# Hybrid DeltaNet and window-attention encoder layer on 8 cores: the gate and query projections use their weight tiles unsplit, in two column tiles

## Chip, cores and metric

The kernel runs on 8 NeuronCores of one Trainium2 chip. The metric is the device time in microseconds (us) of the slowest core. Each core computes 64 of the 512 token rows; every core reads all weights itself and nothing is exchanged between cores.

## What is computed

Only the parts that the change touches, and what consumes them:

```python
n = rmsnorm(h, norm_mix_g[l])                 # h: (1, 512, 2048), float32
proj = n @ w_in[l]
qkv_dn, z_dn, b_f, b_b, a_f, a_b, q_sw, k_sw, v_sw = split_proj(proj)
...
y_dn = bidir_gated_deltanet(...)              # ends with rmsnorm(o, norm_g) * silu(z)
y_sw = window_gqa(q_sw, k_sw, v_sw, attn_sink[l], bias_win)
h = h + concat([y_dn, y_sw]) @ w_out[l]
h = h + memory_cross_attn(rmsnorm(h), rmsnorm(mem), w_q_mem, w_kv_mem, w_o_mem)
f = rmsnorm(h, norm_ffn_g[l])
h = h + (silu(f @ w_gate) * (f @ w_up)) @ w_down
return rmsnorm(h, norm_final_g)
```

z and q_sw are 1024 features each (8 heads of 128), out of 2048 inputs: 16 weight tiles of 128 x 1024 each, the 32 tiles of the title. A core needs both for its own 64 rows only.

## The kernel before

**Order of the work.** The DeltaNet heads (H = 8) go through a software pipeline of stages i = 0 to 8 of 24 slots each. `events(i)` lists a stage's events in order, and every engine walks the same list and does its own part of each event, in order. Stage i holds: the scan over the chunks of head i - 1 (events u, sn, r: one of them per slot, slots 0 to 21), the preparation of head i (tap 1 to 4 in slots 1 to 4, silu in 5, decay in 7, sq in 8, kn in 9, tr in 10, kq in 11, tt in 12, then y and xt in turn in slots 13 to 22), and fills, the weight tiles that TensorE works off in between. Up to stage 6 the fills are the q, k and v tiles of the next head ("dn"). In stage 7 they are the 16 z tiles (slots 0 to 15) and q tiles 0 to 7 (slots 16 to 23), in stage 8 q tiles 8 to 15 (slots 0 to 7) and from slot 9 the local attention's key and value tiles ("skv", `KV_SLOTS`, two events to a tile). After stage 8 `own_events()` follows: the memory keys and values ("m", tiles `N_MKV`), the end of the scan, the local attention ("qt" turns its query), then the output projection, the memory attention and the FFN.

**Scan chain.** In one scan step TensorE does u, ScalarE copies the result with a scale (nb, L883), TensorE does sn, VectorE updates St (L1072 or L1074, then L1081 or L1084), TensorE does r, VectorE makes zb (L1060) for the next u. Each hop is one slot apart, so a weight tile stands between any two of them on TensorE.

**Weight tiles, split.** A tile is loaded by SP's queue (`w_load`, L512) into one of 6 raw slots. ScalarE rounds it to the one-pass format (w_hi, L530), VectorE makes the remainder (w_lo = raw - w_hi, L536), both in rings of R_W = 3; x is kept as such a pair too (xq, with high and low part of the 64 rows side by side as 128 stationary columns). `ahead(n)` in both engines runs the splits LEAD = 2 tiles ahead. A raw slot is loaded again once its last tile's w_lo is made (semaphore lo_done). A z or q tile is then four matmuls in `pass_own` (L546, L547), 128 stationary columns by 512 moving ones: two banks of 512 features, w_hi and w_lo each. High and low rows are added at the end: z is copied with its row scale to `zq` (event zev, L895, two ACTIVATEs), folded by two matmuls against 0/1 matrices into "even heads in rows 0 to 63, odd heads in rows 64 to 127" (event qout, L760 and L761), and goes through silu (L901). q is copied in the same buffer (L905) afterwards and folded head by head at qt (L1368).

**Weight tiles, whole.** From the output projection on, tiles are used unsplit (`w_whole`, `pass_halves`, L557): the float32 tile is the moving operand, two matmuls of 64 stationary columns each take the tile's left and right 512 columns, into rows 0 to 63 and rows 64 to 127 of one bank. The trace shows each of these float32 matmuls as two instructions, so four to a tile.

**Other parts in the way.** Stage 8 also makes xs, the pair of the 320-row window's x for skv, from xs_raw: events xs in slots 0 to 7, 2 x L887 on ScalarE and 2 x L1090 on VectorE each. SP's queue has, after the 16 q tiles, bias (128 x 1280) and wmask (128 x 320), skv tiles 0 to 3, the memory tokens mem_raw (2 x 1 MB, waits for xs), skv tiles 4 to 7 and the memory's tiles. More raw slots come up later, when buffers fall free: after skv, and after "y_tr" in `own_events`.

## Time and profile before

| what | value |
|---|---|
| median of 3 runs | 1105.71 us (1104.77 to 1126.45) |
| profiled execution, time | 1112.08 us |
| its slowest core, span | 1110.3 us (cores: 1096.6 to 1110.3) |
| busy share in the span | PE 85%, PEld 52%, DVE 37%, ACT 27%, POOL 12% |
| chain that ended last | PE 48%, DMA 30%, DVE 9%, ACT 8%, issue 3% |
| read from memory | 230.95 MB, 208 GB/s over the span |

PE is TensorE's matmuls, PEld its weight loads, DVE VectorE, ACT ScalarE, POOL GpSimd, SP SyncE. The page's 40 slices show the DMA engines at 1 to 2 tenths while the heads are worked off, 7 to 8 tenths from 416 us on, and 9 tenths from 610 us to the end. PEclk is the granted TensorE clock as a part of 2.4 GHz.

### The profile page before, as it was taken

What the parts mean: (1) busy time and instruction counts of PE and PEld (TensorE: products, weight loads), DVE (VectorE), ACT (ScalarE), POOL (GpSimd) and SP (SyncE); (2) the same over time, 40 slices, a digit from 0 to 9 for tenths busy, and PEclk for the clock granted to TensorE, in tenths of its full rate; (3) what the DMA queues carried; (4) which work ended last, traced back from release to release, by engine and by line L of the source; (5) the groups of instructions that cost most, each with busy time, mean ns of one, the idle gap of its engine ahead of it and who ended that gap; (6) DMA issues with size and microseconds to landing.
All of it is one profiled execution on the core that took longest, in us unless ns stands there. A gap on an engine that the chain in (4) does not pass through costs nothing.

```text
span 1110.3 us, 15816 instructions; the slowest of 8 cores (1096.6 to 1110.3 us)
## 1 busy us (share of the span) xinstructions
...
## 2 busy tenths in 40 slices
...
DMA packets 67112, 232.51 MB, mean 209 GB/s; under 512 B 9312, under 2 KB 9568, under 8 KB 66016
## 3 DMA queue, kind: packets, MB, share of 16 engines
...
q8 instruction: 50, 0.82, 0.3%
...
HBM read 230.95 MB, written 0.52 MB: 208 GB/s over the span
## 4 chain that ended last, share of the span: by engine, by line
PE 48%; DMA 30%; DVE 9%; ACT 8%; issue 3%; SPq 1%; ACTq 0%
DMA w_more<-w_down 12%; PE ps L557 10%; DMA w_more<-w_up 6%; PE ps L565 6%; PE ps L627 6%; DMA w_more<-w_g 5%; PE ps L568 5%; PE ps L566 5%; DMA w_raw<-w_up 3%; DVE w_lo L536 2%; ACT w_hi L530 2%; DMA w_raw<-w_down 2%; PE ps L735 1%; DVE kT L1025 1%; PE ps L729 1%
## 5 line engine op out<-in xcount | busy, mean ns | idle before, releaser
L557 PE MATMUL ps<-w_more,n 128*64 128x512 f32 x592 | 160.1, 651 | 38.7 <-DMA w_more<-w_up 22.6
L536 DVE TENSOR_TENSOR w_lo<-w_raw,w_hi 128x768 fp32r<-128x768 f32 (+1 forms) x113 | 126.8, 1122 | 105.8 <-ACT w_hi L530 105.5
L565 PE MATMUL ps<-xhl,w_hi 128*128 128x512 f32 x256 | 123.3, 482 | 17.5 <-DVE w_lo L536 17.3
L530 ACT ACTIVATE w_hi<-w_raw 128x768 fp32r<-128x768 f32 (+1 forms) x113 | 105.0, 933 | 84.2 <-PE ps L592 57.0
L557 PEld LDWEIGHTS ps<-w_more,n 128*64 128x64 f32 x592 | 36.8, 143 | 152.9 <-DMA w_more<-w_up 62.1
L557 PE MATMUL ps<-w_more,hid 128*64 128x512 f32 x304 | 83.3, 636 | 34.2 <-DMA w_more<-w_down 33.8
L566 PE MATMUL ps<-xhl,w_hi 128*128 128x512 f32 x256 | 106.4, 416 | 0.0
L568 PE MATMUL ps<-xhl,w_lo 128*128 128x512 f32 x256 | 106.3, 415 | 0.0
L1681 DVE TENSOR_SCALAR usb<-ps,st 128x512 f32<-128x512 f32 x11 | 8.3, 751 | 196.3 <-PE ps L557 196.3
L1591 ACT ACTIVATE gT<-ps 128x256 f32<-128x256 f32 x11 | 4.2, 384 | 282.3 <-PE ps L1475 282.3
L565 PEld LDWEIGHTS ps<-xhl,w_hi 128*128 128x128 f32 x256 | 52.0, 203 | 34.0 <-issue 22.5
L557 PEld LDWEIGHTS ps<-w_more,hid 128*64 128x64 f32 x304 | 16.4, 138 | 99.6 <-DMA w_more<-w_down 80.8
L1686 DVE TENSOR_TENSOR hid<-gT,ps 128x256 f32<-128x256 f32 x11 | 4.6, 422 | 162.6 <-ACT gT L1591 162.6
L568 PEld LDWEIGHTS ps<-xhl,w_lo 128*128 128x128 f32 x256 | 52.2, 204 | 11.7
L566 PEld LDWEIGHTS ps<-xhl,w_hi 128*128 128x128 f32 x256 | 52.7, 206 | 4.3
L557 PE MATMUL ps<-w_raw,n 128*64 128x512 f32 x144 | 39.5, 649 | 8.6 <-DMA w_raw<-w_up 5.6
L883 ACT ACTIVATE nb<-ps,beta 64x128 f32<-64x128 f32 x56 | 20.3, 363 | 90.9 <-PE ps L729 90.5
L729 PE MATMUL ps<-zb,Z 64*64 64x128 f32 x128 | 27.9, 300 | 17.0 <-DVE zb L1065 9.0
L546 PE MATMUL ps<-w_hi,xq 128*128 128x512 f32 x64 | 32.9, 513 | 1.5 <-DVE w_lo L536 1.4
L627 PE MATMUL ps<-T,A 64*64 64x64 f32 x720 | 32.4, 228 | 0.9 <-DVE T L1054 0.9
L592 PE MATMUL ps<-xq,w_lo 128*128 128x68 f32 x128 | 32.7, 256 | 0.0
L735 PE MATMUL ps<-nb,kd 128*128 128x128 f32 x112 | 25.8, 314 | 7.6 <-ACT nb L883 7.6
...
## 6 DMA issues: line engine op xcount, KB each, us to landing
w_more<-w_down SPq DMA_DIRECT2D x76, 512.0 KB, 18.7
w_more<-w_up SPq DMA_DIRECT2D x73, 512.0 KB, 18.9
w_more<-w_g SPq DMA_DIRECT2D x70, 512.0 KB, 19.3
...
w_more<-w_out SPq DMA_DIRECT2D x26, 512.0 KB, 10.8
w_raw<-w_g SPq DMA_DIRECT2D x18, 512.0 KB, 19.0
w_raw<-w_z SPq DMA_DIRECT2D x16, 512.0 KB, 4.8
w_raw<-w_q SPq DMA_DIRECT2D x16, 512.0 KB, 4.6
```

What stands on the lines that cost most here:

```text
L530: act.activation(w_hi[:, n % R_W, 0:wide(n)], raw_tile(n), ACT.Copy).then_inc(S("hi_done"), 1)
L536: dve.tensor_tensor(w_lo[:, n % R_W, 0:wide(n)], raw_tile(n), w_hi[:, n % R_W, 0:wide(n)].bitcast(F32), ALU.subtract).then_inc(S("lo_done" ...
L546: pe.matmul(ps[bank][:, :], x_own, parts[0][:, c0:c0 + 512], start=start, stop=False)
L557: ins = pe.matmul(ps[bank][half_rows[half], :], x_half, w[:, half * 512:(half + 1) * 512], start=start, stop=stop)
L565: pe.matmul(o, wh, h_, start=start and clears, stop=False, skip_group_check=skip)
L566: pe.matmul(o, wh, l_, start=False, stop=False, skip_group_check=skip)
L568: ins = pe.matmul(o, wl, h_, start=False, stop=stop, skip_group_check=skip)
L592: ins = pe.matmul(ps[2][:, 0:BW], parts[1][:, 0:DH], xq[:, k, 0:BW], start=False, stop=sp_, skip_group_check=True)
L627: return eight(bank, lambda o, c, half, rows: pe.matmul(o, left[rows, c, :], right[rows, c, :], start=True, stop=True))
L729: pe.matmul(ps[7][rows, P:2 * P], Z_of(hp)[rows, e // 2, :], B["zb"][rows, e % 2, :], start=True, stop=True)\
L735: pe.matmul(ps[7][:, 2 * P:3 * P], B["kd"][:, hp, e // 2, :], B["nb"][:, e % 2, :], start=True, stop=True)\
L883: act.activation(dst, ps[7][rows, P:2 * P], ACT.Copy, scale=B["beta"][rows, e // 2, h:h + 1]).then_inc(S("new"), 1)
```

## The change

z and q tiles join those that are used whole. The moving operand is the raw float32 tile, and the stationary one is `xo32`, a float32 copy of the own 64 rows of gained x, which GpSimd makes once near the start. With `by_parity` the two halves of a tile are not its left and right 512 columns but its even and odd heads, so that z comes out of one bank in the arrangement that its gate has; silu (with the row scale) is applied straight from the bank in stage 7, slot 16, and the folding matmuls are gone. q comes out in the same way into bank 2, is copied once (`q_rows`, event qev in stage 8, slot 8), and is turned by 4 transposes at qt. Splits run over `SPLIT` only, which leaves z and q out. The first two skv tiles are split by a new event kva in stage 8, slot 5. A raw slot that held a z or q tile is loaded again when TensorE has used the tile (mm_done). The xs events move from stage 8, slots 0 to 7, to stage 7, slots 12 to 19, and skv goes one event per slot from slot 8.

```diff
+SPLIT = [*range(N_Z), *range(N_SKV, N_OUT)]
+NTH = {n: i for i, n in enumerate(SPLIT)}
...
-KV_SLOTS = list(range(9, 24)) + [23]
+KV_SLOTS = list(range(8, 24))
...
+            if 12 <= s < 20:
+                out.append(("xs", s - 12))
         if i == H:
             if s < 8:
-                out += [("xs", s), ("q", 8 + s)]
+                out.append(("q", 8 + s))
+            if s == 5:
+                out.append(("kva", 0))
             if s == 8:
-                out.append(("qout", 0))
+                out.append(("qev", 0))
...
     def w_load(sp, n, src):
         _, last = RING[n]
-        if last >= N_OUT:
+        if last in NTH:
+            sp.wait_ge(S("lo_done"), NTH[last] + 1)
+        elif last >= 0:
             sp.wait_ge(S("mm_done"), last + 1)
-        elif last >= 0:
-            sp.wait_ge(S("lo_done"), last + 1)
...
+        sides = w.rearrange("p (j two d) -> p two j d", two=2, d=DH) if by_parity else w.rearrange("p (two n) -> p two n", two=2)
         for half, x_half in enumerate((x_left, x_right)):
-            ins = pe.matmul(ps[bank][half_rows[half], :], x_half, w[:, half * 512:(half + 1) * 512], start=start, stop=stop)
+            ins = pe.matmul(ps[bank][half_rows[half], :], x_half, sides[:, half], start=start, stop=stop)
...
-                    parts = w_parts(pe, n)
-                    pass_own(pe, parts, 0, b0, x_own(e), e == 0, e == KD - 1)
-                    pass_own(pe, parts, 512, b0 + 1, x_own(e), e == 0, e == KD - 1).then_inc(S("mm_done"), 1)
+                    w = w_whole(pe, (N_Z if kind == "z" else N_Q) + e)
+                    pass_halves(pe, w, 1 if kind == "z" else 2, xo32[:, e, :], xo32[:, e, :], e == 0, e == KD - 1,
+                                by_parity=True)
...
-                elif kind == "z":
-                    ahead(N_Z + e + LEAD)
+                elif kind == "kva":
+                    ahead(N_SKV + 1)
                 elif kind == "zev":
                     act.wait_ge(*once("rs_col"))
                     act.wait_ge(S("mm_done"), N_Q)
-                    for b in range(2):
-                        act.activation(XS["zq"][:, b * 512:(b + 1) * 512], ps[1 + b][:, :], ACT.Copy, scale=B["rs_o"][:, 0:1])\
-                            .then_inc(S("zq_ev"), 1)
...
+                    act.activation(zs[:, :, :].rearrange("p j d -> p (j d)"), ps[1][:, :], ACT.Silu, scale=B["rs_o"][:, 0:1])\
+                        .then_inc(once("zs_done")[0], 1)
                     nc.scalar.preload_act_table_set(LN_EXP)
+                elif kind == "qev":
                     act.wait_ge(S("mm_done"), N_SKV)
...
+                    act.activation(XS["q_rows"][:, :], ps[2][:, :], ACT.Copy, scale=B["rs_o"][:, 0:1]).then_inc(once("q_ev")[0], 1)
...
+        pool.tensor_copy(xo32[:, :, :], xg[:, :, mid]).then_inc(once("xo32")[0], 1)
...
-                for h in range(H):
-                    ins = pe.matmul(ps[6][:, h * OWN:(h + 1) * OWN], XS["zq"][:, h * DH:(h + 1) * DH], ii, start=True, stop=True)
+                for j in range(PAIRS):
+                    ins = pe.transpose(ps[6][:, j * P:(j + 1) * P], XS["q_rows"][:, j * DH:(j + 1) * DH], ident)
```

**ScalarE, stage 8, slots 4 to 8.** Before, with w_hi the splits (of q14, q15, skv tile 0 and 1), xs the window's x, E the decays, zs the gate and zq the query's copies:

```order
L887 ACTIVATE xs<-xs_raw,prm 128x320 [waits x_in1] x2
L530 ACTIVATE w_hi<-w_raw 128x1024 [waits mm_done,w_in14]
L887 ACTIVATE xs<-xs_raw,prm 128x320 [waits x_in1] x2
L530 ACTIVATE w_hi<-w_raw 128x1024 [waits mm_done,w_in15]
L883 ACTIVATE nb<-ps,beta 64x128 [waits u]
L887 ACTIVATE xs<-xs_raw,prm 128x320 [waits x_in1] x2
L530 ACTIVATE w_hi<-w_raw 128x1024 [waits mm_done,w_in0]
L834 ACTIVATE E<-ps 128x256 [waits at,es,decay]
L887 ACTIVATE xs<-xs_raw,prm 128x320 [waits x_in1] x2
L530 ACTIVATE w_hi<-w_raw 128x1024 [waits mm_done,w_in1]
L901 ACT_TABLE_LOAD
L901 ACTIVATE zs<-ps 128x512 [waits tensor_once]
```

And now, from the last scan copies ahead of kva:

```order
L882 ACTIVATE nb<-ps,beta 64x128 [waits u] x2
L541 ACTIVATE w_hi<-w_raw 128x1024 [waits mm_done,w_in0]
L541 ACTIVATE w_hi<-w_raw 128x1024 [waits mm_done,w_in1]
L882 ACTIVATE nb<-ps,beta 64x128 [waits u]
L833 ACTIVATE E<-ps 128x256 [waits at,es,decay]
L898 ACTIVATE q_rows<-ps,rs_o 128x512 [waits mm_done]
```

The xs rows and the splits of q are gone; the splits of skv tiles 0 and 1 stand together ahead of the third scan copy, and the gate's silu with its table load is no longer here.

**ScalarE, stage 7, slots 12 to 19, now.** xs is the window's x, zs the gate, newf the last scan copy of the head:

```order
L886 ACTIVATE xs<-xs_raw,prm 128x320 [waits x_in0] x6
L882 ACTIVATE nb<-ps,beta 64x128 [waits u]
L886 ACTIVATE xs<-xs_raw,prm 128x320 [waits x_in0] x2
L893 ACT_TABLE_LOAD [waits mm_done]
L893 ACTIVATE zs<-ps,rs_o 128x512 [waits vector_once]
L895 ACT_TABLE_LOAD
L886 ACTIVATE xs<-xs_raw,prm 128x320 [waits x_in1] x4
L882 ACTIVATE nb<-ps,beta 64x128 [waits u]
```

Before, ScalarE had here one w_hi per slot and the two copies of z; now it has the xs pairs, the silu and two table loads.

**TensorE, stage 8, slots 6 to 8.** Before, with L729, L735 and L720 the scan's u, sn and r, L627 the decays, L546 and L547 the q tile and L760 the folding of z:

```order
L735 MATMUL ps<-nb,kd 128x128 [waits new]
L627 MATMUL ps<-cst,cg 64x64 [waits yev,cg]
L627 MATMUL ps<-cst,cg 64x64 x7
L546 MATMUL ps<-w_hi,xq 128x512 [waits lo_done]
L547 MATMUL ps<-w_lo,xq 128x512
L546 MATMUL ps<-w_hi,xq 128x512
L547 MATMUL ps<-w_lo,xq 128x512
L720 MATMUL ps<-St,kT 128x128 [waits s]
L760 MATMUL ps<-zq,cst 128x512 [waits vector_once,zq_ev]
```

Now (xo_119 is xo32, L566 the matmul of `pass_halves`, L574 the first of skv):

```order
L744 MATMUL ps<-nb,kd 128x128 [waits new]
L636 MATMUL ps<-cst,cg 64x64 [waits yev,cg]
L636 MATMUL ps<-cst,cg 64x64 x7
L566 MATMUL ps<-w_raw,xo_119 64x512 [waits w_in15]
L566 MATMUL ps<-w_raw,xo_119 64x512
L729 MATMUL ps<-St,kT 128x128 [waits s]
L574 MATMUL ps<-xs,w_hi 128x320 [waits scalar_once,lo_done,xs_lo]
```

The tile waits for its load instead of its split; sn and the decays stand ahead of the last q tile as before, and skv follows r directly.

## Rows read from the trace of the kernel before

**Rows 1.** Windows by stretch: us, then busy (x count) PE, PEld, DVE, ACT, POOL; PEclk; DMA share; GB/s

```profile
422.40:458.90 36.50, 27.11 (x135) 18.27 (x135) 26.77 (x48) 21.05 (x34) 8.50 (x20) 0.77 0.88 273
458.90:484.90 26.00, 25.64 (x314) 19.70 (x312) 22.84 (x39) 15.86 (x20) 0.73 (x1) 1.00 0.72 223
484.90:512.10 27.20, 18.53 (x72) 11.95 (x73) 21.55 (x35) 21.28 (x35) 1.50 (x2) 0.81 0.68 209
512.10:560.50 48.40, 48.38 (x541) 45.56 (x542) 21.10 (x37) 11.06 (x15) 11.01 (x13) 0.96 0.40 129
608.00:760.00 152.00, 144.57 (x636) 68.37 (x636) 23.31 (x49) 26.68 (x69) 0.00 (x0) 0.82 0.98 322
760.00:1110.30 350.30, 254.89 (x1026) 65.01 (x1022) 13.80 (x23) 13.56 (x26) 0.00 (x0) 0.97 0.98 322
```

**Rows 2.** Timeline of TensorE, stages 7 and 8: start, us, then [idle before <-releaser]

```profile
441.54 0.79 PE L546 MATMUL ps<-w_hi,xq 128*128 128x512 f32 x1
...
454.18 0.63 PE L682 MATMUL ps<-cst,kT 128*128 128x128 f32 x4 [1.22 <-DVE qown L1033]
...
460.04 0.32 PE L627 MATMUL ps<-cst,Z 64*64 64x64 f32 x2
...
482.79 0.50 PE L546 MATMUL ps<-w_hi,xq 128*128 128x512 f32 x1
...
483.82 0.39 PE L546 MATMUL ps<-w_hi,xq 128*128 128x512 f32 x1
...
486.68 0.40 PE L729 MATMUL ps<-zb,Z 64*64 64x128 f32 x2 [1.78 <-DVE zb L1065]
487.01 0.50 PE L546 MATMUL ps<-w_hi,xq 128*128 128x512 f32 x1
...
506.49 0.38 PE L720 MATMUL ps<-St,kT 128*128 128x128 f32 x2
...
512.12 0.39 PE L565 MATMUL ps<-xs,w_hi 128*128 128x320 f32 x1 [2.58 <-ACT zq L905]
```

**Rows 3.** Timeline of TensorE, whole tiles in the FFN: one alone, four in a row

```profile
846.04 1.08 PE L557 MATMUL ps<-w_more,n 128*64 128x512 f32 x4 [0.53 <-DMA w_more<-w_up]
...
904.97 3.74 PE L557 MATMUL ps<-w_more,n 128*64 128x512 f32 x16
```

**Rows 4.** Timeline of VectorE, stage 7, slots 4 and 9

```profile
439.39 1.22 DVE L536 TENSOR_TENSOR w_lo<-w_raw,w_hi 128x1024 fp32r<-128x1024 f32 x1
...
453.21 0.68 DVE L1032 TENSOR_TENSOR kT<-kT,sqb 128x512 f32<-128x512 f32 x1
```

**Rows 5.** Timeline of ScalarE, stage 7, slots 5 to 8, and stage 8, slot 8

```profile
442.93 1.06 ACT L530 ACTIVATE w_hi<-w_raw 128x1024 fp32r<-128x1024 f32 x1
...
450.99 1.04 ACT L530 ACTIVATE w_hi<-w_raw 128x1024 fp32r<-128x1024 f32 x1
...
507.40 1.28 ACT L901 ACT_TABLE_LOAD   x1
508.69 0.60 ACT L901 ACTIVATE zs<-ps 128x512 f32<-128x512 f32 x1
```

**Rows 6.** DMA issues of 400 to 520 us: KB each, median us from issue to landing

```profile
w_raw<-w_q SPq DMA_DIRECT2D x16, 512.0 KB, 4.6
...
w_raw<-w_skv SPq DMA_DIRECT2D x8, 512.0 KB, 7.6
```

**Rows 7.** Timelines of GpSimd, VectorE and TensorE, the start

```profile
10.97 0.95 POOL L1125 MEMSET ATf<- 128x1024 f32 x1
12.00 2.00 POOL L1126 TENSOR_TENSOR xo_raw<-xo_raw 128x1088 f32<-128x1088 f32 x1
...
38.32 2.04 DVE L536 TENSOR_TENSOR w_lo<-w_raw,w_hi 128x768 fp32r<-128x768 f32 x1
...
17.27 0.76 PE L565 MATMUL ps<-xhl,w_hi 128*128 128x512 f32 x1 [17.27 <-DVE w_lo L536]
```

**Rows 8.** Timelines of TensorE: the query's folding, and four transposes

```profile
603.19 1.89 PE L1368 MATMUL ps<-cst,zq 128*128 128x64 f32 x16
...
704.38 0.75 PE L1241 MATMUL ps<-cst,h 128*128 128x128 f32 x4
```

More of the change, by code:

```diff
@@ L125 @@
 RING = ring_plan()
+SPLIT = [*range(N_Z), *range(N_SKV, N_OUT)]
+NTH = {n: i for i, n in enumerate(SPLIT)}
 SLOTS_MORE = sum(GROWTH.values())
 ONCE = {
-    "tensor_once": ["gates_mm", "gates_tr", "gsum_mm", "rs_tr", "z_mm", "m_sum", "qt", "y_tr", "sy_tr", "m_col", "qmt", "mpt",
+    "tensor_once": ["gates_mm", "gates_tr", "gsum_mm", "rs_tr", "m_sum", "qt", "y_tr", "sy_tr", "m_col", "qmt", "mpt",
                     "mo", "om_tr"],
+    "scalar_once": ["zs_done", "q_ev"],
+    "gpsimd_once": ["xo32"],
     "vector_once": ["eps_done", "wgl_done", "xo_sum", "gfs", "gsel", "g_done", "rs_w", "rs_col", "ks", "y_dn", "m_colev", "mk", "m_inv"],
@@ L412, in build @@
     })
-    assert end_mm <= offset_of["zq"] and MT <= TS
+    assert end_mm <= offset_of["q_rows"] and MT <= TS
     (B, end_dn) = place(at_dn, {
@@ L436, in build @@
     })
+    (XO, _) = place(end_dn + 4 * (24 + 8 * PAIRS), {"xo32": ([P, KD, OWN], F32)})
+    xo32 = XO["xo32"]
     x_raw, x_sq, wg, wghl, x_acc, xo_raw, xg, xo_acc = START.values()
@@ L520, in __call__ @@
         def __call__(self, upto):
-            while self.n <= min(upto, N_OUT - 1):
+            while self.n < len(SPLIT) and SPLIT[self.n] <= upto:
                 self.step(self.n)
@@ L525, in hi_step, with step @@
     def hi_step(act):
-        def step(n):
+        def step(i):
+            n = SPLIT[i]
             act.wait_ge(*landed(n))
-            if n >= R_W:
-                act.wait_ge(S("mm_done"), n - R_W + 1)
-            act.activation(w_hi[:, n % R_W, 0:wide(n)], raw_tile(n), ACT.Copy).then_inc(S("hi_done"), 1)
+            if i >= R_W:
+                act.wait_ge(S("mm_done"), SPLIT[i - R_W] + 1)
+            act.activation(w_hi[:, i % R_W, 0:wide(n)], raw_tile(n), ACT.Copy).then_inc(S("hi_done"), 1)
         return Ahead(step)
     def lo_step(dve):
-        def step(n):
-            dve.wait_ge(S("hi_done"), n + 1)
-            dve.tensor_tensor(w_lo[:, n % R_W, 0:wide(n)], raw_tile(n), w_hi[:, n % R_W, 0:wide(n)].bitcast(F32),
+        def step(i):
+            n = SPLIT[i]
+            dve.wait_ge(S("hi_done"), i + 1)
+            dve.tensor_tensor(w_lo[:, i % R_W, 0:wide(n)], raw_tile(n), w_hi[:, i % R_W, 0:wide(n)].bitcast(F32),
                               ALU.subtract).then_inc(S("lo_done"), 1)
@@ L540, in w_parts @@
     def w_parts(pe, n):
-        pe.wait_ge(S("lo_done"), n + 1)
-        return w_hi[:, n % R_W, 0:wide(n)], w_lo[:, n % R_W, 0:wide(n)]
-    def pass_own(pe, parts, c0, bank, x_own, start, stop):
-        pe.matmul(ps[bank][:, :], x_own, parts[0][:, c0:c0 + 512], start=start, stop=False)
-        return pe.matmul(ps[bank][:, :], x_own, parts[1][:, c0:c0 + 512], start=False, stop=stop)
+        i = NTH[n]
+        pe.wait_ge(S("lo_done"), i + 1)
+        return w_hi[:, i % R_W, 0:wide(n)], w_lo[:, i % R_W, 0:wide(n)]
     def w_whole(pe, n):
@@ L754, in tensor_dn @@
                     ins.then_inc(once("rs_tr")[0], 1)
-                elif kind == "qout":
-                    pe.wait_ge(S("zq_ev"), 2)
-                    pe.wait_ge(*once("rs_col"))
-                    zq = XS["zq"][:, :].rearrange("p (j two d) -> p j two d", two=2, d=DH)
-                    pe.matmul(ps[0][:, :], ii_even, zq[:, :, 0, :], start=True, stop=False)
-                    pe.matmul(ps[0][:, :], ii_odd, zq[:, :, 1, :], start=False, stop=True).then_inc(once("z_mm")[0], 1)
                 elif kind == "skv":
@@ L1106, in vector_dn @@
                     ins.then_inc(once("rs_w")[0], 1)
-                elif kind == "z":
-                    ahead(N_Z + e + LEAD)
                 elif kind == "zout":
@@ L1114, in vector_dn @@
                     dve.tensor_copy(B["rs_o"][:, 0:1], ps[0][:, 0:1]).then_inc(once("rs_col")[0], 1)
-                elif kind == "q":
-                    ahead(N_Q + e + LEAD)
+                elif kind == "kva":
+                    ahead(N_SKV + 1)
                 elif kind == "skv":
```

26 lines of the change are left out of this document (7 added, 19 removed).

## The prediction

> **What bounds the kernel now.** I read the windows by stretch first, then the timelines of TensorE, VectorE and ScalarE in stages 7 and 8, then the landing times. From 608 us to the end the DMA engines are 98% busy at 322 GB/s [rows 1]: that part, 502 us, is a fixed number of bytes at a fixed rate. It can start earlier, since what opens it (more raw slots, freed by skv and by y_tr) hangs on TensorE, but it cannot get shorter. So the change is worth what it moves the start of that part, and the place to look is 422 to 608 us.
>
> There TensorE is the bound only in part. In 422.4 to 458.9 (stage 7 up to slot 11) it is busy 27.1 of 36.5 us, in 484.9 to 512.1 (stage 8 up to the first skv matmul) 18.5 of 27.2, while VectorE and ScalarE are busy for 21 to 27 us in each. In between, slots 12 to 23, it is busy 25.6 of 26.0, and in skv 48.4 of 48.4 [rows 1]. So there are two loose stretches, where the scan chain waits behind splits, and two tight ones.
>
> **The change, step by step.** Durations are of the profiled execution, 1112.08 us, whose slowest core spans 1110.3; that is 6.4 us above the median of 1105.71. I take the difference from both.
>
> *Stage 7, slots 0 to 10.* The transposes of slot 10 start at 454.18, after a wait [rows 2]. Three kinds of work disappear from the chain ahead of them. Four w_lo stand between the taps of slots 1 to 4 on VectorE, 1.22 us each with the last at 439.39 [rows 4]: 4.9. ScalarE's w_hi at 442.93, 1.06, stands between the silu and the scan copy on which the decays wait [rows 5]: 1.1. Between the norm's ScalarE work and kn at 453.21 [rows 4] there is a w_hi at 450.99 [rows 5] and its w_lo: 2.2. Together 8.2. What the chain consists of afterwards is the taps, silu and norm themselves. Bounds: if something else is late next, only the taps' share, 5; if every wait of the stretch goes too (36.5 less 27.1 us), 9.4. I take 8.2, as the three places are each on the chain.
>
> *Stage 7, slots 11 to 23.* tt starts at 460.04 [rows 2], paced by GpSimd, whose input comes 8.2 earlier as well. From here TensorE is the bound. A split tile takes 1.03 us from start to start (482.79 to 483.82) [rows 2]. A whole one takes 1.08 alone and 3.74 for four, so 0.89 for each further one [rows 3]: 0.14 less, for 12 tiles 1.7. The xs pairs put on VectorE and ScalarE here about what the splits take off. New is slot 16: a table load of 1.28, silu 0.60 and, by the order, a second load [rows 5] make 3.2 us, where the z copies took 1.3. ScalarE's two xs follow, and VectorE, in order, waits for them with zb and Yt behind; TensorE's work of slots 16 and 17 covers 4.4 us of that, so I charge 1.2. Below nothing is excluded, since nothing leaves slot 16; above it is 3.2, the whole block. The activation table switch has a price in the Trainium skill too: "ScalarE: Activation LUTs", What ACT_TABLE_LOAD costs, gives 1.28 us and 1.38 of drain for each switch. Here the silu starts at 508.69, where the load of 507.40 ends [rows 5], so the row shows no drain behind the load; by the page the sum would be 2.8 us smaller.
>
> *Stage 6.* Its last slots lose the splits of z tiles 0 and 1; TensorE is busy nearly all the time there: 0.5, between 0 and 2.3 (a w_hi and a w_lo).
>
> TensorE is then through with stage 7 at 484.9 - (8.2 + 1.7 - 1.2 + 0.5) = 475.7, 9.2 earlier.
>
> *Stage 8, the first wait.* u of slot 0 waits 1.78 us for zb, which stands behind splits [rows 2]. Now it stands behind nothing that the two tiles ahead don't cover: 1.8, between 0 and 1.8.
>
> *Stage 8, slots 0 to 8.* Before, 486.68 to 512.12, 25.4 us [rows 2]. Counting from u of slot 0: a slot is now a scan step, 0.33 (486.68 to 487.01) [rows 2], and a tile, 0.89, 1.2 together; q14 would end at 8.5. But kva stands on ScalarE ahead of the scan copy of slot 6, and it waits for skv tiles 0 and 1 to land. Their slots are freed by q10 and q11, at 3.7 and 4.9, behind bias and wmask in SP's queue; so they are issued at 3.9 and 5.1. With the 7.6 us to landing that w_skv has [rows 6], tile 1 is there at 12.7, split on ScalarE at 13.8, and the scan copy is made at 14.2. Behind it wait, on TensorE, sn, the decays and q15: 0.4, 1.1 and, after a pause of over 5 us at the lower clock, 1.6 (at 441.54 a matmul of a tile takes 0.79 where 487.01 takes 0.50 [rows 2]). Then r, and the copy of q, 0.7: skv starts at 18.0. That is 25.4 - 18.0 = 7.4 gained, less 0.3 for u of slot 9, which now comes after the first skv event: 7.1. In it are the gate's folding, silu and two table loads (507.4 to 510.6), which are on the chain now and leave it. Bounds by landing: 4.6 as w_q has it [rows 6], 3 us more gained; as much later than 7.6 as 4.6 is earlier, 3 us less.
>
> *skv and after.* The same matmuls on a TensorE that is never idle, 48.4 us, moved as a whole. SP's queue sends mem_raw (2 MB, 6.5 us at 322 GB/s) ahead of skv tile 4, which isn't wanted for four more slots of 3 us: nothing. At qt 16 matmuls, 1.89, become 4 transposes, 0.75 [rows 8]: 1.1 on a TensorE that runs through there.
>
> *Start.* GpSimd's copy of 1024 elements per row costs between 0.95 (a memset of 1024) and 2.0 (1088 elements, two inputs) [rows 7], after 14.2 us, in a pause. VectorE's remainder and w_lo ahead of the first matmul at 17.27 fall in it, and w_lo takes 2.04 instead of 0.95 where GpSimd works beside it, as at 38.32 [rows 7]: between 0 and 0.9, I take 0.4 lost. "SBUF — State Buffer", Who interferes with whom, in the Trainium skill states that a VectorE instruction with two SBUF inputs contends with a GpSimd one that reads SBUF. The row at 38.32 agrees; if VectorE stood still for the whole copy, it would be the 0.9, and the sum 0.5 smaller.
>
> Sum: 9.2 + 1.8 + 7.1 + 1.1 - 0.4 = 18.8 us. 1112.1 - 18.8 = 1093.3 for this execution, 1105.7 - 18.8 = **1086.9** for the median.
>
> **Rivals.**
>
> *kva waits for nothing (chance 0.20).* If the skv tiles land in 4.6 us or the last q tiles come slower, so that the loads are no longer late, stage 8 up to skv takes 9 slots of 1.2, 1.1 of decays and 0.9 of copy, some 13 us instead of 18: 1082. For it speaks that w_q's median landing is 4.6. Against it speaks that the q tiles of stage 8 ask for 0.52 MB every 1.2 us, above the 322 GB/s at which the engines are full [rows 1], with bias and wmask (0.8 MB) ahead.
>
> *Less comes off stage 7 (0.20).* A ring slot is freed by TensorE's use of a z tile and not by its split, so the loads come later; and TensorE, with more pauses up to slot 10, has the lower clock for longer (PEclk is 0.77 there already [rows 1]), so its links of the chain cost more. With 5 instead of 8.2 in the first stretch and 4 us more of landing time in stage 8: 1105.7 - 11.6 = 1094.
>
> *The two column tiles don't overlap (0.04).* The moving operand is now read with a step, by heads. If it made the pairs run one after the other, a tile would be 1.8, 0.8 more than a split one, on the 12 tiles of the tight stretch 9.4, against a gain of 1.7: 1105.7 - 18.8 + 11.1 = 1098. Against it: the whole tiles of the FFN overlap, 4 instructions of some 0.64 in 1.08 [rows 3], and the step changes neither rows nor columns of the array.
>
> *Slower: the clock stays low in the tight stretches (0.04).* Slots 11 to 23 run at PEclk 1.00 and skv at 0.96 [rows 1]. If the thinner work up to slot 11 left TensorE at 1.2 GHz through slots 12 to 23, a matmul of 0.50 would take 0.79 and the 26 us some 41: 15 more; the same over the first 10 us of skv, 6 more: 1086.9 + 21 = 1108. It decides from about 30 us of tight work at the lower level. Against it: PEclk is 0.77 up to 458.9 us and 1.00 right behind, as soon as the work is dense [rows 1].
>
> *Not what it says:* that the splits weren't bounding anything, and the time stays within 3 us (0.03).
>
> **How the numbers follow.** The forecast's case, 0.49, reaches from 1083.5 to 1091. Range 1079 to 1096: below it takes in the first rival with the 9.4 of stage 7, above it the second; the cases outside hold about 0.15. About 2% is what a measurement of this kernel can tell from no change; that is 22.1 us, 1083.6. Faster by more: the first rival and the forecast's lowest edge, 0.25. Slower by over 2%: 0.02. Within: 0.73.
>
> **What would show it.** VectorE's w_lo and ScalarE's w_hi on w_raw gone between 422 and the first skv split; the slot 10 transposes at 446 us, not 454; a wait of TensorE's u of slot 18 for zb, about 1 us; in stage 8 a wait of sn in slot 7 of some 5 us for the scan copy, with ScalarE's w_hi waiting for the DMA of skv; skv's first matmul at 494, and the last part still at 98% DMA. It is wrong if skv starts at 494 and the end doesn't follow, which would mean that the last part isn't bytes at a rate; if the tiles of stage 7 wait for DMA; or if a tile takes over 1.1 us at full clock.

## The result, and the profile after

The kernel after takes 1089.62 us (median of 4 runs, 1089.17 to 1094.38), the kernel before 1105.32 beside it. The ratio is 0.9858, with an interval of 0.9833 to 0.9883: 15.7 us less, where 18.8 were forecast. A difference under 2% is counted as the same here; that there is one is clear, since the interval leaves out 1. A second measurement on another chip (the first run of the experiments) gives 1091.51 against 1105.87, ratio 0.9867 [0.9846, 0.9888].

In some executions the cores of one die, or of both, run at a lower granted clock and the time is over 1.5% longer; the ratios, and every figure below that is called counted, leave these out. Since the time is that of the slowest of 8 cores, two finer measures are used below beside it. One is the median over the counted spans of all cores, on the chip of the second measurement: 1101.35 us before (88 spans), 1086.55 after (48 spans), 14.8 less. The other is a table of stretches, read on each of the 8 cores from TensorE's timeline and averaged. For it the kernel before was profiled once more.

The page of the changed kernel, span, busy shares and chain:

```profile
span 1092.6 us, 15684 instructions; the slowest of 8 cores (1081.9 to 1092.6 us)
PE 917.5 (84%) x6340; PEld 537.1 (49%) x6340; DVE 372.3 (34%) x772; ACT 265.6 (24%) x508; POOL 127.0 (12%) x225
PE 45%; DMA 32%; DVE 11%; ACT 8%; issue 3%; SPq 0%; POOL 0%; ACTq 0%
```

The windows by stretch, cut at the same places of the program as in [rows 1] (stage 7 to slot 11; the rest of stage 7; stage 8 to the first skv matmul; skv; two parts of the tail), same columns:

```profile
413.20:441.00 27.80, 22.97 (x132) 9.83 (x132) 13.02 (x37) 9.98 (x22) 5.53 (x19) 0.88 0.90 285
441.00:467.00 26.00, 25.24 (x315) 13.23 (x314) 16.89 (x43) 12.54 (x24) 0.90 (x2) 1.00 0.82 264
467.00:488.90 21.90, 14.37 (x68) 5.37 (x67) 5.32 (x11) 4.50 (x8) 1.34 (x2) 0.79 0.98 316
488.90:537.30 48.40, 48.37 (x537) 44.98 (x538) 20.89 (x38) 10.71 (x15) 8.24 (x9) 0.96 0.36 124
588.00:740.00 152.00, 144.63 (x635) 69.46 (x635) 23.31 (x49) 26.72 (x69) 0.00 (x0) 0.81 0.97 315
740.00:1092.60 352.60, 250.87 (x1026) 63.22 (x1022) 13.78 (x23) 13.56 (x26) 0.00 (x0) 0.99 0.98 323
```

Against [rows 1]: the first stretch went from 36.5 to 27.8 us, with VectorE busy 13 us instead of 27 and the clock at 0.88 instead of 0.77. The second is as long as before. The third went from 27.2 to 21.9 only, and its DMA engines, at 0.68 before, are now full (0.98). Skv and the tail are what they were.

TensorE's timeline, the rows that answer to [rows 2] (transposes of slot 10; tt; two tiles in a row of slots; u of slot 18; u of slot 0 in stage 8; then to the first skv matmul, L574):

```profile
438.14 0.63 PE L691 MATMUL ps<-cst,kT 128*128 128x128 f32 x4
439.14 0.69 PE L697 MATMUL ps<-kT 128*64 128x64 f32 x16
442.16 0.33 PE L636 MATMUL ps<-cst,Z 64*64 64x64 f32 x2
451.86 1.08 PE L566 MATMUL ps<-w_raw,xo 128*64 128x512 f32 x4
452.87 0.49 PE L729 MATMUL ps<-St,kT 128*128 128x128 f32 x2
455.74 0.43 PE L738 MATMUL ps<-zb,Z 64*64 64x128 f32 x2 [0.76 <-DVE zb L1052]
467.01 0.43 PE L738 MATMUL ps<-zb,Z 64*64 64x128 f32 x2
475.82 1.08 PE L566 MATMUL ps<-w_raw,xo 128*64 128x512 f32 x4
484.19 0.79 PE L744 MATMUL ps<-nb,kd 128*128 128x128 f32 x2 [7.29 <-ACT nb L882]
484.92 1.12 PE L636 MATMUL ps<-cst,cg 64*64 64x64 f32 x16
485.96 1.97 PE L566 MATMUL ps<-w_raw,xo 128*64 128x512 f32 x4
487.87 0.80 PE L729 MATMUL ps<-St,kT 128*128 128x128 f32 x2
488.93 0.60 PE L574 MATMUL ps<-xs,w_hi 128*128 128x320 f32 x1 [0.26 <-ACT q_rows L898]
```

A tile that stands alone takes 1.01 us to the next start (451.86 to 452.87). The 1.78 us wait of u is gone at 467.01. In its place stands one of 7.29 us in sn, and behind it the decays and q15 run at the lower clock.

ScalarE's timeline: the gate's silu between its table loads, then stage 8:

```profile
450.52 1.28 ACT L893 ACT_TABLE_LOAD   x1
451.82 0.69 ACT L893 ACTIVATE zs<-ps,rs_o 128x512 f32<-128x512 f32 x1
452.52 1.28 ACT L895 ACT_TABLE_LOAD   x1
481.40 1.06 ACT L541 ACTIVATE w_hi<-w_raw 128x1024 fp32r<-128x1024 f32 x1 [9.33 <-DMA w_raw<-w_skv]
482.69 1.06 ACT L541 ACTIVATE w_hi<-w_raw 128x1024 fp32r<-128x1024 f32 x1 [0.24 <-DMA w_raw<-w_skv]
483.78 0.36 ACT L882 ACTIVATE nb<-ps,beta 64x128 f32<-64x128 f32 x1
```

SP's queue (start, us of the row's issues), and, from the DMA view of 410 to 500 us, the median landing time, which answers to [rows 6]:

```profile
470.30 0.47 SPq L1721 DMA_DIRECT2D bias<-bias  x1
471.63 4.26 SPq L522 DMA_DIRECT2D w_raw<-w_skv  x4
475.95 1.44 SPq L1727 DMA_DIRECT2D mem_raw<-mem  x2
...
w_raw<-w_skv SPq DMA_DIRECT2D x8, 512.0 KB, 9.8
```

Skv tile 0 is issued at 471.63 and split at 481.40. TensorE's u of slot 6 is through at 475.82, where q14 starts behind it, but the scan copy nb stands behind the two splits and starts at 483.78. The chain of work that ended last, followed through this stretch, goes over the landing of skv tile 1 (start, us, what):

```profile
472.72 9.95 DMA w_raw<-w_skv
```

The stretches in the mean over 8 cores, in us. "After" is the mean of its two profiles.

| stretch | before (its second profile) | after | less | forecast |
|---|---|---|---|---|
| start to the first matmul | 17.64 | 18.38 | -0.7 | -0.4 |
| first z tile, from the span's start | 415.4 | 415.5 | -0.1 | +0.1 |
| z0 to the transposes of slot 10 | 30.39 | 21.64 | 8.8 | 8.2 |
| transposes to tt | 5.48 | 4.02 | 1.5 | 0 |
| tt to u of slot 0, stage 8 | 26.56 | 25.04 | 1.5 | 0.5 + 1.8 |
| u of slot 0 to skv | 25.49 | 22.32 | 3.2 | 7.1 |
| skv to y_tr | 94.3 | 94.3 | 0 | 1.1 |
| y_tr to the end | 503.4 | 503.7 | -0.4 | 0 |

The forecast of the second row is the start's -0.4 and the 0.5 us that stage 6 was to gain.

### The profile page after: what moved, and what is told of

It is laid out like the page before. It is cut to its first block, busy times and chain, and to the rows that moved or that the text cites. A ratio compares the mean times of both kernels' runs of the same rounds, so it can differ in the third digit from the quotient of the medians.

```text
span 1092.6 us, 15684 instructions; the slowest of 8 cores (1081.9 to 1092.6 us)
## 1 busy us (share of the span) xinstructions
PE 917.5 (84%) x6340; PEld 537.1 (49%) x6340; DVE 372.3 (34%) x772; ACT 265.6 (24%) x508; POOL 127.0 (12%) x225
## 4 chain that ended last, share of the span: by engine, by line
PE 45%; DMA 32%; DVE 11%; ACT 8%; issue 3%; SPq 0%; POOL 0%; ACTq 0%
PE ps L566 11%; DMA w_more<-w_g 10%; DMA w_more<-w_down 9%; DMA w_more<-w_up 7%; PE ps L636 6%; PE ps L574 5%; PE ps L577 4%; PE ps L575 4%; DMA w_raw<-w_up 4%; DVE w_lo L548 2%; DVE kT L1017 2%; DMA w_raw<-w_g 2%; DVE vT L1017 2%; ACT w_hi L541 1%; PE ps L744 1%
## 5 line engine op out<-in xcount | busy, mean ns | idle before, releaser
L566 PE MATMUL ps<-w_more,n 128*64 128x512 f32 x592 | 153.6, 618 | 45.4 <-DMA w_more<-w_up 27.0
L574 PE MATMUL ps<-xhl,w_hi 128*128 128x512 f32 x256 | 118.7, 464 | 21.2 <-DVE w_lo L548 20.6
L548 DVE TENSOR_TENSOR w_lo<-w_raw,w_hi 128x768 fp32r<-128x768 f32 (+1 forms) x81 | 88.3, 1091 | 91.5 <-ACT w_hi L541 91.1
L566 PEld LDWEIGHTS ps<-w_more,n 128*64 128x64 f32 x592 | 33.9, 137 | 156.3 <-DMA w_more<-w_up 68.8
L566 PE MATMUL ps<-w_more,hid 128*64 128x512 f32 x304 | 80.4, 614 | 33.5 <-DMA w_more<-w_down 33.1
L575 PE MATMUL ps<-xhl,w_hi 128*128 128x512 f32 x256 | 102.6, 401 | 0.0
L577 PE MATMUL ps<-xhl,w_lo 128*128 128x512 f32 x256 | 102.5, 400 | 0.0
L541 ACT ACTIVATE w_hi<-w_raw 128x768 fp32r<-128x768 f32 (+1 forms) x81 | 71.6, 885 | 81.4 <-PE ps L601 51.3
L574 PEld LDWEIGHTS ps<-xhl,w_hi 128*128 128x128 f32 x256 | 49.3, 193 | 36.9 <-issue 25.2
L566 PEld LDWEIGHTS ps<-w_more,hid 128*64 128x64 f32 x304 | 16.0, 135 | 96.9 <-DMA w_more<-w_down 79.8
L577 PEld LDWEIGHTS ps<-xhl,w_lo 128*128 128x128 f32 x256 | 49.2, 192 | 11.6
L575 PEld LDWEIGHTS ps<-xhl,w_hi 128*128 128x128 f32 x256 | 49.6, 194 | 4.3
L566 PE MATMUL ps<-w_raw,n 128*64 128x512 f32 x144 | 39.2, 651 | 9.4 <-DMA w_raw<-w_up 5.5
L744 PE MATMUL ps<-nb,kd 128*128 128x128 f32 x112 | 26.0, 315 | 17.0 <-ACT nb L882 16.9
L566 PE MATMUL ps<-w_raw,xo 128*64 128x512 f32 x128 | 36.1, 645 | 0.0
L744 PEld LDWEIGHTS ps<-nb,kd 128*128 128x128 f32 x112 | 18.3, 195 | 29.1 <-ACT nb L882 18.8
```

Of the source, the lines that this page charges most:

```text
L541: act.activation(w_hi[:, i % R_W, 0:wide(n)], raw_tile(n), ACT.Copy).then_inc(S("hi_done"), 1)
L548: dve.tensor_tensor(w_lo[:, i % R_W, 0:wide(n)], raw_tile(n), w_hi[:, i % R_W, 0:wide(n)].bitcast(F32), ALU.subtract).then_inc(S("lo_done" ...
L566: ins = pe.matmul(ps[bank][half_rows[half], :], x_half, sides[:, half], start=start, stop=stop)
L574: pe.matmul(o, wh, h_, start=start and clears, stop=False, skip_group_check=skip)
L575: pe.matmul(o, wh, l_, start=False, stop=False, skip_group_check=skip)
L577: ins = pe.matmul(o, wl, h_, start=False, stop=stop, skip_group_check=skip)
```

## Experiments

The first four rows ran on one chip, beside a kernel before of 1105.87 us (counted 1105.70, cores 1101.35), the next two on one with 1106.34 (1106.32, 1101.90), the last two on one with 1102.96 (1102.96, 1098.80). "Time" is the median of all runs, "counted" that of the counted ones, "cores" the median over their cores' spans. Three more executions were profiled and not timed against before: the kernel before and four w_lo put back on the second chip, mem_raw later on the third.

| run | time | counted | ratio to before [95%] | cores | cores, less than before on its chip |
|---|---|---|---|---|---|
| changed kernel again | 1091.51 | 1091.51 | 0.9867 [0.9846, 0.9888] | 1086.55 | 14.8 |
| kva late | 1087.90 | 1087.90 | 0.9852 [0.9823, 0.9882] | 1082.10 | 19.3 |
| skv first | 1088.37 | 1087.73 | 0.9836 [0.9813, 0.9859] | 1083.45 | 17.9 |
| the three of stage 8 | 1087.40 | 1085.39 | 0.9839 [0.9796, 0.9882] | 1079.40 | 22.0 |
| splits put back, results not used | 1106.07 | 1103.12 | 0.9993 [0.9963, 1.0024] | 1098.80 | 3.1 |
| silu in slot 21 | 1090.42 | 1090.42 | 0.9858 [0.9839, 0.9876] | 1085.00 | 16.9 |
| xs back in stage 8 | 1088.06 | 1088.06 | 0.9856 [0.9838, 0.9875] | 1082.45 | 16.4 |
| best | 1081.11 | 1077.97 | 0.9783 [0.9754, 0.9813] | 1072.70 | 26.1 |

### The yardstick, and the kernel before once more

> The changed kernel itself, once more, as the yardstick for the three runs beside it: 1089.6 us again within 1. It also tests the reading of the tail. In the profiled executions of both kernels, y_tr to the end took 501.8 us in the mean over the cores before (cores entering it between 596.6 and 608.0 us) and 503.8 after (between 579.5 and 587.6). Theory 'the cores share the bandwidth of the memory, so the closer together they enter, the longer each takes': again 503 to 505 with a spread of entry of 8 us. Rival 'chance of one execution': a mean anywhere between 501 and 505, without regard to the spread.

> The kernel before itself, profiled once more. Two things in the comparison hang on its one profiled execution, in which some cores had a mean clock of 0.92 to 0.95: the tail of 501.8 us from y_tr to the end (503.0 to 503.8 in three of the four executions of the changed kernel and its variants), and the start of the z tiles at 413.6 us on the cores least held up (414 to 416 in those four). Theory 'the change costs 2 us in the tail': the tail is 501 to 502 again. Rival 'the tail varies by 2 us from one execution to another': it is 503 to 504 here. For the start: z0 at 413.5 to 414 on the fastest cores if the copy of the own rows on GpSimd costs 1 us, else at 414.5 to 416.

Measured: 1091.51 us, tail 503.75 with a spread of entry of 5.4 us. The kernel before has a tail of 503.4 in its second profile. So the 501.8 of its first one was that execution's, and the tail shows no cost of the change. "The closer together, the longer" falls too: over the variants below, spreads of 3.6, 10.1 and 11.6 us go with tails of 503.0, 502.1 and 503.6, in no order. Three variants (mem_raw later, xs back, the best) ran where the kernel before takes 1102.96 us, and have tails of 500.3 to 500.9: a chip differs from the next by more than the tail does within one. As to the start, the first matmul comes 0.74 us later, and z0, the first z tile, comes at 415.4 before and 415.5 after, so that of the 0.74 us next to nothing is seen there. The earliest cores have 412.2 and 414.1 before, 412.4 and 414.6 after, which fits neither of the two expectations.

### Does the wait for skv's landing hold stage 8 up?

```diff
-            if s == 5:
+            if s == 7:
                 out.append(("kva", 0))
```

> The split of skv tiles 0 and 1 (event kva) stands in slot 7 of stage 8 instead of slot 5, behind the scan copy of slot 6 and the decays on ScalarE. Theory A 'ScalarE waits in order for the landing of skv's tiles, and the scan copy, sn, the decays and the last q tile pile up behind it': with them out of the way, skv starts as soon as tile 0 is split; u of slot 0 to skv goes from 21.9 us to 18.2, TensorE's 7.3 us wait in sn is gone, and the time falls by 3 to 4 us against the changed kernel. Rival B 'the landing alone sets skv's start, what is behind it is small': under 1 us.

Measured: u of slot 0 to skv 18.5 us, 3.8 less than 22.3; time 3.6 us below the changed kernel on the same chip, cores 4.5. TensorE's waits of this stretch (core 5):

```profile
475.80 0.68 PE L636 MATMUL ps<-cst,cg 64*64 64x64 f32 x16
484.01 0.60 PE L574 MATMUL ps<-xs,w_hi 128*128 128x320 f32 x1 [6.11 <-ACT q_rows L898]
```

The decays are done at 476 us at full clock, not at 486; TensorE now stands idle in one piece, ahead of skv, for the splits and the copy of q behind them. Theory A holds, with its 3.7 us.

### What sets the landing?

The order in SP's queue:

```diff
+        for n in range(2):
+            w_load(sp, N_SKV + n, a["w_skv"][n])
         sp.wait_ge(S("kn"), H)
         sp.dma_start(bias[:, :, :], a["bias"]).then_inc(S("bias_in"), 16)
         sp.dma_start(wmask[:, :], a["wmask"]).then_inc(S("bias_in"), 16)
-        for n in range(4):
+        for n in range(2, 4):
             w_load(sp, N_SKV + n, a["w_skv"][n])
```

> SP's queue issues skv tiles 0 and 1 ahead of bias and wmask instead of behind them; nothing else. Theory A 'the DMA engines are full in stage 8 and a transfer lands when the bytes ahead of it are through': 0.82 MB fewer ahead of skv tile 0 at 318 GB/s are 2.6 us; skv lands and starts 2.6 us earlier, 1087.0 us. Rival B 'the landing is bound by the freeing of the ring slots (q10 and q11) and by a latency of its own': skv tile 0 lands under 1 us earlier and the time stays within 1 us of the changed kernel.

Measured: 19.65 us to skv, 2.7 less; counted time 3.8 us less, cores 3.1. Tile 0 is issued at 472.77 (core 5) and split 7.25 us later, not 9.8:

```profile
480.02 1.06 ACT L541 ACTIVATE w_hi<-w_raw 128x1024 fp32r<-128x1024 f32 x1 [6.53 <-DMA w_raw<-w_skv]
```

The other side, what is issued behind: mem_raw after skv tiles 4 and 5.

```diff
             w_load(sp, N_SKV + n, a["w_skv"][n])
+        for n in range(4, 6):
+            w_load(sp, N_SKV + n, a["w_skv"][n])
         sp.wait_ge(S("xs_lo"), KD)
...
-        for n in range(4, KD // 2):
+        for n in range(6, KD // 2):
```

> The memory tokens' two transfers (2 MB), issued 0.2 us behind skv tile 3 in the changed kernel, are issued behind skv tiles 4 and 5 instead. It asks why skv's tiles land 9.8 us after their issue where 7.6 was assumed. Theory 'all transfers that are under way share the 16 engines, so 2 MB issued behind skv tiles 0 and 1 slow these down': skv tile 1 lands 1 to 2 us earlier, and u of slot 0 to skv falls from 22.3 us (mean over the cores of two executions) to 20.5 or 21. Rival 'a transfer waits only for what was issued ahead of it': 22.3 within 0.4.

Measured: 22.1 us, the same within 0.2. Tile 0 is issued at 473.21 (core 5), and its split again starts 9.96 us later:

```profile
483.17 1.06 ACT L541 ACTIVATE w_hi<-w_raw 128x1024 fp32r<-128x1024 f32 x1 [9.41 <-DMA w_raw<-w_skv]
```

So a transfer waits for the bytes issued ahead of it and not for those behind: 0.82 MB ahead of it are 2.5 us, 2 MB behind it nothing. The Trainium skill, "DMA: Bandwidth & Descriptors", HWDGE ordering, states that on each DMA engine descriptors are consumed in ring order, and these two runs agree. The landing time can then be added up: the q tiles in flight have a median landing of 5.1 us here, and bias, wmask and the tile itself are 1.34 MB, 4.2 us at 318 GB/s; together 9.3, where 9.8 was measured.

> Both edits together (kva in slot 7, skv tiles 0 and 1 ahead of bias and wmask), and the memory tokens' 2 MB issued behind skv tiles 4 and 5. Theory 'stage 8 waits for the landing and for what piles up behind it': both add, skv starts 14 to 16 us after u of slot 0 instead of 21.9, the bound being 9 slots of 1.43 us and the copy of q; the time is 6 to 7 us below the changed kernel, about 1083. Rival 'the gain is taken back in the tail, where 162 MB go at 322 GB/s and the slowest core waits for bytes': skv starts earlier by as much, the time falls by 4 us at most.

Measured with all three edits: 15.3 us to skv, 7.0 less, a little more than the first two together (3.8 + 2.7). The cores end 7.15 us earlier; their tail is 503.6, so the rival's reason falls. The counted time is 6.1 us lower (1085.39), as the theory had it. The interval of the ratio is wide, 0.9796 to 0.9882, so whether this variant is 2% faster than before stays undecided: in two of the five counted runs a pair of cores with a mean clock of 0.94 to 0.96 ended last, at 1087.6 and 1096.8 us, beside cores at 1074 to 1081.

### Which part of stage 7's gain is the splits?

```diff
+                elif kind == "z":
+                    if 1 <= e <= 4:
...
+                        dve.tensor_tensor(w_lo[:, e % 2, 0:W], xo32[:, :, :].rearrange("p k n -> p (k n)"), xo32[:, :, :].rearrange("p k n -> p (k n)"), ALU.subtract)
```

> The changed kernel with four subtractions of the size of a w_lo (128x1024, two SBUF inputs, result not used) put back on VectorE in stage 7, slots 1 to 4, behind the tap of each slot; ScalarE and TensorE as in the changed kernel. Theory A 'the w_lo between the taps are on the chain of the head's preparation, 1.22 us each': z0 to the transposes of slot 10 goes from a mean of 21.6 us over the cores to 26.5. Rival B 'TensorE's work or the waits behind splits elsewhere set the pace, the taps have room': under 1.5 us more.

Measured: 24.7 us, 3.1 more than 21.6: between the two. VectorE's timeline (core 5) shows why:

```profile
426.75 1.21 DVE L1103 TENSOR_TENSOR w_lo<-xo 128x1024 fp32r<-128x1024 f32 x1
...
429.85 0.28 DVE L1017 SCALAR_TENSOR_TENSOR qown<-raw_q,prm,qown 128x64 f32<-128x64 f32 x1
430.04 1.22 DVE L1103 TENSOR_TENSOR w_lo<-xo 128x1024 fp32r<-128x1024 f32 x1
```

The fourth stands behind the last tap (qown at 429.85), and the silu doesn't wait for it. Three of 1.22 are on the chain: 3.7, of which 3.1 show at the transposes. The forecast's "4.9" counted four.

The forecast of 26.5 missed by this. All 16 pairs put back, with the coupling of VectorE to ScalarE:

```diff
+                    highs.append(act_own.inc(act.activation(w_hi[:, e % 3, 0:W], xo32[:, :, :].rearrange("p k n -> p (k n)"), ACT.Copy)))
...
+                    dve.wait_ge(act_own.sem, highs[e])
+                    flat = xo32[:, :, :].rearrange("p k n -> p (k n)")
+                    lows.append(dve_own.inc(dve.tensor_tensor(w_lo[:, e % 3, 0:W], flat, flat, ALU.subtract)))
```

> The changed kernel with a rounding copy on ScalarE (128x1024, as a w_hi) and a subtraction on VectorE (128x1024, as a w_lo, waiting for the copy) put back for each of the 16 z tiles, in their slots in stage 7; their results are not used, TensorE still takes the tiles whole. It asks how much of what stage 7 gained, 8.9 us from z0 to the transposes, 1.5 from there to tt and 1.4 from tt to u of slot 0 in the mean over the cores, comes from the splits being gone, and how much from a tile's shorter time on TensorE. Theory A 'up to slot 11 all of it is the splits': z0 to the transposes 29 to 31 us, transposes to tt 5.5, and the time rises by 9 to 12 us to 1099 to 1102. Theory B 'TensorE's tile time has a share of it': under 27 us and 4.5.

Measured: 30.47 us from z0 to the transposes (before: 30.39), 5.46 to tt (before: 5.48), 27.36 to u. Cores 4 to 7 alone give 30.2, 5.6 and 27.4; cores 2 and 3 came to stage 7 some 18 us late. The waits are back, that of [rows 2] and the one for zb in front of tt, here on core 0:

```profile
443.52 0.63 PE L692 MATMUL ps<-cst,kT 128*128 128x128 f32 x4 [1.28 <-DVE qown L1032]
...
448.75 0.32 PE L739 MATMUL ps<-zb,Z 64*64 64x128 f32 x1 [1.15 <-DVE zb L1059]
```

The ratio to the kernel before is 0.9993, and its interval, 0.9963 to 1.0024, takes in no difference; the counted median (1103.12) and the cores' spans have 3.2 and 3.1 us left, which is what stage 8 gained. The expected 1099 to 1102 was just missed. Theory A holds: up to slot 11, all of it is the splits, though TensorE uses the tiles in the new way. One thing is not put back: no tile waits for its split. Before, a tile waited 1.0 us for w_lo and r behind it 1.2 to 2.1 for St; here St's wait alone is 3.2 on core 0.

### Where silu and xs stand

```diff
-            if s == KD:
+            if s == 21:
                 out.append(("zev", 0))
```

> The gate's silu with its two table loads (event zev) stands in slot 21 of stage 7 instead of slot 16, behind all xs. Theory A 'ScalarE's 3.3 us in slot 16 hold back xs, VectorE waits for xs and so does zb, on which TensorE waits 0.76 us at slot 18': tt to u of slot 0 falls from 24.85 us to 24.1, and the time by 0.8. Rival B 'it only moves the block: the scan copy of slot 21 comes late and u or z waits instead': 24.8 or more, no gain or up to 2 us of loss.

Measured: tt to u of slot 0 is 23.9 us on seven cores, 0.95 less than 24.85, and the wait for zb in front of slot 18 is gone. On the eighth it is 25.35, since z tiles are waited for there (1.3 us in two waits for their landing). By the time (1090.42) it can't be told from the changed kernel; by the cores' spans it is 2 us better against before, more than the stretch explains. Theory A holds for the stretch.

```diff
-            if 12 <= s < 20:
-                out.append(("xs", s - 12))
...
-                out.append(("q", 8 + s))
+                out += [("xs", s), ("q", 8 + s)]
```

> The xs events are back in stage 8, slots 0 to 7, where they stood before the change; all else as in the changed kernel. It asks what moving them brought. Theory A 'in stage 7 they are hidden but for the wait of u at slot 18, in stage 8 they would stand behind the wait for skv's landing and hold back mem_raw and skv tiles 4 to 7 behind it in SP's queue': tt to u of slot 0 falls by 0.8 us, to 24.0, u of slot 0 to skv rises by 1 to 2, skv waits for tile 4, and the time rises by 1 to 4. Rival B 'the place of xs is free': within 1 us of the changed kernel.

Measured: tt to u of slot 0 23.9 again, u of slot 0 to skv 22.25, unchanged, skv to y_tr 93.3: no wait for tile 4. The ratio to before is that of the changed kernel (0.9856), the cores are 1.6 us better against before. The forecast 1 to 2 us more in stage 8 did not come, so theory A holds in its first half only. The move of xs brought nothing by itself: it takes 0.95 us in stage 7, because the silu stands among xs there, and gives nothing back in stage 8, where ScalarE waits anyway.

### The version that beats both

The edits of stage 8, silu in slot 21, the split of skv tile 0 alone ahead of the copy of q, and the float32 copy on ScalarE:

```diff
                 elif kind == "kva":
-                    ahead(N_SKV + 1)
+                    ahead(N_SKV)
...
+        act.activation(xo32[:, :, :], xg[:, :, mid], ACT.Copy).then_inc(once("xo32")[0], 1)
...
-        pool.tensor_copy(xo32[:, :, :], xg[:, :, mid]).then_inc(once("xo32")[0], 1)
```

> What helped, together: the order of SP's queue of the run with all three edits of stage 8, the split of skv tile 0 alone in slot 7 (tile 1 follows behind the copy of q, which stood 1.7 us behind the two splits there), the gate's silu in slot 21, and the own rows' float32 copy on ScalarE, where it is idle from 12.3 us on, instead of on GpSimd. Theory: stage 8 up to skv 14.3 us instead of 22.3 (one w_hi of 1.06 less than the 15.3 of that run), tt to u of slot 0 23.9 instead of 24.9, the first matmul at 17.4 us as in the kernel before instead of 18.2: 9.8 us in sum below the changed kernel on every core; median of the time about 1081. Rival 'the tail takes part of it back': skv starts as early, but the median over the cores' spans falls by 7 or less from the 1086.5 us of the changed kernel.

Measured: 1081.11 us (counted 1077.97), ratio 0.9783 [0.9754, 0.9813], which lies on both sides of 2%, so that it is faster is clear and that it is so by 2% is not; cores 26.1 us below before, 11.3 more than the changed kernel's 14.8 (9.8 expected). First matmul 17.5 us, tt to u 23.9, u to skv 14.35. What is left of the wait, on core 5:

```profile
474.73 0.68 PE L635 MATMUL ps<-cst,cg 64*64 64x64 f32 x16
478.56 0.39 PE L573 MATMUL ps<-xs,w_hi 128*128 128x320 f32 x1 [1.73 <-DVE w_lo L547]
```

## Why the prediction was right, and where it missed

**What bounds the kernel**: held. The tail takes the same time at 98% DMA, and what is gained ahead of it reaches the end: 14.9 us less from z0 to skv, 14.8 at the cores' ends.

**Stage 7, slots 0 to 10, 8.2 us**: measured 8.8, and the cause is shown, since putting the splits back puts back 8.8. The working was not as good as the sum: the taps' term is 3.1 to 3.7 and not 4.9, as the fourth w_lo stands behind the last tap, and the rest, 5 to 5.7, is more than the 3.3 of the other two places. What the forecast left out is TensorE's clock. In this stretch the cores have a granted clock of 0.72 to 0.83 before and of 0.85 to 1.00 after, and after the change the stretch is longer the lower the clock is: 20.0 us on the four cores (of the 16 of two profiles) where it is 1.00, 21.6 on the five at 0.92, 22.1 to 22.9 on the seven at 0.85. The rival "less comes off" had expected more pauses and a lower clock here; the pauses became fewer. How much of the 8.8 the clock makes is not shown.

**A step that was missing**: from the transposes to tt nothing was forecast, since GpSimd was taken for the pace. It gained 1.5. What went is, for the most part, a wait of TensorE for zb in front of u, which stands next to tt. In the second profile of the kernel before (core 2):

```profile
447.39 0.69 PE L688 MATMUL ps<-kT 128*64 128x64 f32 x16
...
451.64 0.32 PE L729 MATMUL ps<-zb,Z 64*64 64x128 f32 x1 [0.82 <-DVE zb L1060]
```

On this core the stretch takes 5.35 us at full clock, as on 12 of the 16 cores of the two profiles before; after, it takes 4.02 on every core, without a pause. Of the 1.33, 0.82 is this wait and the rest tenths at the other steps, and with the splits put back a wait of 1.15 for zb stands there again. The clock has a small part only: on the other 4 cores before, that of [rows 2] among them, the pause ahead of the transposes is followed by the lower clock, the same 16 small matmuls take 1.08 to 1.12, and the stretch 5.85 to 5.87. That is 0.5 us on those, 0.1 in the mean.

**Slots 11 to 23, 1.7 less 1.2**: the size of the tile was off. 0.89 is the step within a row of tiles; between scan steps each stands alone and takes 1.01, so the tiles gained little: 26.56 less the 1.78 wait is 24.78 before, and 23.9 with the silu out of the way, 0.9 less in all instead of 1.7. Of that 12 tiles at 0.02 less are 0.2; the other 0.7 is not taken apart. The silu's block cost 0.95, where 1.2 was charged. Net, without u's wait, -0.1 to -0.3 instead of +0.5. The table load's 1.28 us is followed by the silu at once (450.52 and 1.28, then 451.82), as the forecast had it; the further 1.38 of drain in the Trainium skill's "ScalarE: Activation LUTs", What ACT_TABLE_LOAD costs, shows at neither load.

One sign that was to speak against the prediction did show: on 3 of the 16 cores of the two profiles after, tiles of stage 7 wait for their landing, here on core 1:

```profile
441.84 1.08 PE L566 MATMUL ps<-w_raw,xo 128*64 128x512 f32 x4 [1.23 <-DMA w_raw<-w_z]
```

These are cores that had the clock at 1.00 up to the transposes. Two of them give 1.2 to 1.3 of the 2.6 us gained there back, the third 0.5; in the mean over the cores it is 0.2.

**u's wait, 1.8**: gone, as said.

**Stage 8 up to skv, 7.1**: this is the term that failed; it brought 3.2. The mechanism was right in each of its parts: sn waits for the scan copy, this for ScalarE's splits, these for the landing, and the rest runs at the lower clock behind it. On core 5 skv came at 21.9 us after u, not at 18.0, and the 3.9 come from three sizes. Tile 1 landed 9.95 us after its issue and not 7.6 (2.3): 7.6 was the median of skv's tiles before, whose first ones were loaded with the DMA engines at 0.68, while here a tile of 0.52 MB is asked for every 1.4 us (six slots from 467.01 to u of slot 6, whose end is at 475.82), above what the engines bring, so that there is always a backlog ahead. It was issued 5.7 us after u and not 5.1, since the slot is 1.4 us and not 1.22, again the lone tile (0.6). And from the end of the scan copy to skv it is 4.8 us (484.14 to 488.93) and not 3.8, since sn takes 0.73 and not 0.4, q15 1.9 and not 1.6, and each handover its tenths (1.0). The landing stayed within the bound set for it (3 us later than 7.6), but with the other two sizes off the gain came out under the 4.1 that this bound gives. The rival "less comes off stage 7" named the later landing as its second half, and that half came without its first.

**qt, 1.1**: the four transposes take 0.60, and from qt to y_tr it is 3.27 us instead of 4.61, 1.3 less (on 14 of the 16 cores; 3.71 on two). But in the mean nothing is left of it from skv to y_tr. Up to the first wait for mem the cores take 51.6 us from skv instead of 50.9, and 50.1 instead of 49.6 where the clock is 1.00 throughout: u of slot 9, which the forecast had put behind skv's first event, is in it. And in the first profile of the changed kernel two cores with a mean clock of 0.957 and 0.948 take 98.0 and 98.7 from skv to y_tr, the others 93.3 to 95.6; its second profile has 93.7 in the mean, 0.6 less than before. Behind the first wait for mem some cores have a stretch of matmuls at the lower clock, 1.5 us in all; that stands on 4 of 16 cores before and on 5 of 16 after, so the change has no visible part in it.

**Start, -0.4**: measured -0.7. VectorE's remainder of 64 columns took 1.07 beside GpSimd's copy (first the kernel before, core 6, then the changed kernel, core 5):

```profile
15.00 0.21 DVE L918 TENSOR_TENSOR xq<-xg,xq 128x64 fp32r<-128x64 f32 x1
...
14.90 1.79 POOL L1118 COPY xo<-xg 128x1024 f32<-128x1024 f32 x1
15.71 1.07 DVE L910 TENSOR_TENSOR xq<-xg,xq 128x64 fp32r<-128x64 f32 x1
```

It ends when the copy ends (16.78 and 16.69), so it stood still for it. With the copy on ScalarE (the best version, core 2) it is short again, and the first matmul is at 17.5:

```profile
14.95 0.21 DVE L910 TENSOR_TENSOR xq<-xg,xq 128x64 fp32r<-128x64 f32 x1
```

This is the case of the Trainium skill's "SBUF — State Buffer", Who interferes with whom (a VectorE instruction with two SBUF inputs against a GpSimd one that reads SBUF), and the trace agrees; the forecast took half of what the page's rule gave, 0.9.

Sum of what came otherwise: +0.6 and +1.5 in stage 7 up to tt, -0.8 from there to u, -3.9 in stage 8, -1.1 at qt, -0.2 up to the first z tile, and -0.4 in the tail, which is within its scatter. That is 14.5 instead of 18.8; the cores' spans say 14.8, the time 15.7.
